# Receptance and gate projections with the own tokens as weights, keys and values with wide moving tiles, and norms through logarithm and exponential

**Profiler page.** The page is one execution under the profiler, slowest core; times in us unless marked ns, Lnnn a source line. Parts: engine busy times, 40 slices in busy tenths (PEclk is TensorE's granted clock), DMA queues, the critical chain, the costliest instruction groups (busy, mean ns, idle before and its releaser), DMA issues.

```text
span 844.2 us, 15120 instructions; the slowest of 8 cores (836.6 to 844.2 us)
## 1 busy us (share of the span) xinstructions
PE 724.8 (86%) x6814; PEld 448.3 (53%) x6814; DVE 255.5 (30%) x364; ACT 166.4 (20%) x271; POOL 48.8 (6%) x46
## 2 busy tenths in 40 slices
PE   4998989999999999999999999996766666666665
PEld 3888989779975555664465776432222122122111
DVE  3759677975322332113620242200000000000000
ACT  4374472021321211112200111210000000000000
POOL 0335413000000000000000000000000000000000
PEclk9999999999999999999999999999999999999999
DMA  8944444996578998899999999999999999999995
GB/s 275 340 159 150 160 152 158 290 331 241 181 235 264 314 341 299 281 341 341 342 346 338 334 342 343 344 336 337 338 346 341 330 344 341 346 324 346 344 346 187
DMA packets 34928, 250.07 MB, mean 296 GB/s; under 512 B 3952, under 2 KB 4080, under 8 KB 5040
## 3 DMA queue, kind: packets, MB, share of 16 engines
q1 hardware_dynamic: 34272, 246.14, 86.0%
q0 software_dynamic: 448, 2.88, 1.0%
q10 hardware_dynamic: 144, 0.08, 0.1%
HBM read 248.83 MB, written 0.26 MB: 295 GB/s over the span
## 4 chain that ended last, share of the span: by engine, by line
PE 58%; DMA 33%; DVE 6%; ACT 2%; issue 1%; SPq 0%; POOL 0%; DVEq 0%; ACTq 0%
PE st L467 21%; DMA ring<-in_panels 17%; PE st L439 7%; PE mb L496 7%; PE st L570 5%; DMA vT<-in_panels 4%; DMA ring<-in_out_panels 4%; DMA MTT<-in_panels 4%; DMA vecs<-in_out_panels 4%; PE st L805 3%; PE st L528 2%; PE st L529 2%; PE st L530 2%; PE st L450 2%; DVE wlo L1216 1%; PE mb L646 1%
## 5 line engine op out<-in xcount | busy, mean ns | idle before, releaser
L467 PE MATMUL st<-ring,vecs 128*64 128x512 f32 x336 | 80.5, 604 | 31.4 <-DMA ring<-in_panels 30.9
L528 PE MATMUL st<-xhi,whi 128*128 128x256 f32 x256 | 75.8, 296 | 7.9 <-DVE wlo L1216 5.7
L1541 DVE TENSOR_TENSOR chain<-st,vecs 128x256 f32<-128x256 f32 x11 | 4.7, 425 | 235.7 <-ACT vecs L1162 235.7
L529 PE MATMUL st<-xlo,whi 128*128 128x256 f32 x256 | 73.9, 289 | 0.0
L530 PE MATMUL st<-xhi,wlo 128*128 128x256 f32 x256 | 73.9, 289 | 0.0
L467 PE MATMUL st<-ring,hn 128*64 128x512 f32 x272 | 67.5, 607 | 0.0
L467 PEld LDWEIGHTS st<-ring,vecs 128*64 128x64 f32 x336 | 22.0, 136 | 79.1 <-issue 42.5
L439 PE MATMUL st<-hn,ring 128*128 128x256 f32 (+1 forms) x288 | 52.9, 346 | 11.2 <-DMA ring<-in_panels 11.2
L439 PEld LDWEIGHTS st<-hn,ring 128*128 128x128 f32 x288 | 46.2, 197 | 18.3 <-DMA ring<-in_panels 11.2
L528 PEld LDWEIGHTS st<-xhi,whi 128*128 128x128 f32 x256 | 50.4, 197 | 10.0 <-DVE wlo L1216 6.4
L876 ACT ACTIVATE by_tokens<-st,rs 128x512 f32<-128x512 f32 x23 | 15.8, 687 | 200.5 <-PE st L467 200.5
(11 more groups left out here) (328 smaller groups left out, 949.7 us busy)
## 6 DMA issues: line engine op xcount, KB each, us to landing
ring<-in_panels SPq DMA_DIRECT2D x133, 1024.0 KB, 15.4
vecs<-in_panels SPq DMA_DIRECT2D x25, 1024.0 KB, 25.5
MTT<-in_panels SPq DMA_DIRECT2D x14, 1024.0 KB, 30.8
kT<-in_panels SPq DMA_DIRECT2D x11, 1024.0 KB, 23.1
vT<-in_panels SPq DMA_DIRECT2D x11, 1024.0 KB, 22.0
hn<-in_panels SPq DMA_DIRECT2D x10, 1024.0 KB, 32.8
ring<-in_out_panels SPq DMA_DIRECT2D x7, 1024.0 KB, 34.0
gates<-in_panels SPq DMA_DIRECT2D x6, 1024.0 KB, 33.6
```

Source lines behind the costliest of these rows:

```text
L467: last = mm(b[halves[k % 2], :], tokens(k), w[:, k % KW * NC:(k % KW + 1) * NC], start=k < 2, stop=k >= kd - 2)
L528: mm(dst, w_hi, xhi[:, k, :], start=k == 0, stop=False)
L529: mm(dst, w_hi, xlo[:, k, :], start=False, stop=False)
```

**Starting point.**

| what | before |
|---|---|
| median of 3 runs | 845.5 us (844.84 to 862.77) |
| profiled execution | 846.32 us, its span 844.2 us |
| TensorE (PE) busy | 724.8 us, 86% |
| VectorE (DVE) busy | 255.5 us, 30% |
| ScalarE (ACT) busy | 166.4 us, 20% |
| HBM read | 248.83 MB, 295 GB/s over the span |
| chain that ended last | PE 58%, DMA 33%, DVE 6%, ACT 2% |

**Task.**

```python
hn = rms_norm(h, norm_mix[l])
proj = hn @ w_in[l]
q, k, v, p_rwkv, gates = jnp.split(proj, [...], axis=-1)
# in rwkv7_time_mix:
xs = p_rwkv + mu * (token_shift(p_rwkv) - p_rwkv)      # needs the token before
r, k, v, xw, xa, xg = jnp.split(xs, [...], axis=-1)
w = -jax.nn.softplus(-(w0 + jnp.tanh(xw) @ w2)) - 0.5
a = jax.nn.sigmoid(a0 + xa @ a2)
g = jax.nn.sigmoid(xg) @ g2
kk = (k * k_k).reshape(B, S, H, N)
kk = kk / jnp.maximum(jnp.sqrt(jnp.sum(kk * kk, axis=-1, keepdims=True)), 1e-12)
...
y = wkv7_scan(rh, decay, kh, vh, -kk, kk * ah)
```

**Change tried.** Four things. (1) `k` and `v`: tokens stationary (two blocks of 128), 512 weight columns moving, results copied by ScalarE and turned back by transposes. Four panels are loaded together, a quarter of each into each slot. (2) `xg` and `r` become narrow projections of the 64 own tokens; the one token before them is done on VectorE, which multiplies every weight row by that token's value and adds it up per partition (`last_token`, 48 instructions), and TensorE adds the partitions with a column of ones. The panel slots of `xg` and `r` are released only when VectorE is done with them too. (3) The first two gate chunks (8 panels) go ahead of `g2`, and fewer fillers are taken in the later WKV steps. (4) The keys' norm: `exp(-0.5 ln(x))` on ScalarE in place of a square root there and a reciprocal on VectorE; the unit keys come after the loop. Some VectorE work is placed at other quarters.

```diff
-         + ["aq"] * 8 + ["xg"] * 2 + ["r"] * 8 + ["g2"] + ["gates"] * 32 + ...
+         + ["aq"] * 8 + ["xg"] * 2 + ["r"] * 8 + ["gates"] * 8 + ["g2"] + ["gates"] * 24 + ...
-FILLS |= {"fv0": 3, "fv1": 3, "fv2": 3, "fv3": 3, "o": 4, "nrk": 1}
+FILLS |= {"fv0": 2, "fv1": 2, "fv2": 2, "fv3": 2, "o": 1, "nrk": 1}
-    FILLS |= {f"{n}_{_l}": 1 for n in ("x0", "x1", "x2", "x3", "z0", "z1", "z2", "z3")}
+    FILLS |= {f"{n}_{_l}": 1 for n in ("x0", "x1", "x2", "x3", "z0", "z2")}
...
+                if i in SPLIT:
+                    g, j = divmod(SPLIT.index(i), GROUP)
+                    four = a["panels"][SPLIT[GROUP * g]:SPLIT[GROUP * g] + GROUP]
+                    src = four[:, :, j * QW:(j + 1) * QW].rearrange("n p w -> p n w")
...
-                    for k in range(KD):
...
-                        mm(dst, w_hi, xhi[:, k, :], start=k == 0, stop=False)
-                        mm(dst, w_hi, xlo[:, k, :], start=False, stop=False)
-                        last = mm(dst, w_lo, xhi[:, k, :], start=False, stop=k == KD - 1)
+                for t in range(QUARTERS):
...
+                    for n in range(2):
+                        x_hi, x_lo = (x[:, k, n * P:(n + 1) * P] for x in (xhi, xlo))
+                        mm(b[n][:, :], x_hi, whi[:, t, :], start=k == 0, stop=False)
+                        mm(b[n][:, :], x_lo, whi[:, t, :], start=False, stop=False)
+                        last = mm(b[n][:, :], x_hi, wlo[:, t, :], start=False, stop=k == KD - 1)
...
-            def shifted_own(names, panels):
...
-                        last = mm(b[:, j % per * (CH + 1):(j % per + 1) * (CH + 1)], w[:, k * P:(k + 1) * P], with_last(k),
...
-            fillers = [shifted_own(["xg"], 2), shifted_own(["r0", "r1"], PAIRS), gate_lora(), narrow("gates", mine),
+            fillers = [gate_lora_in(), narrow("r", mine, turn_before=("xg", 0), turn_last=False),
+                       narrow("gates", mine, turn_before=("r", 1), turn_last=False, chunks=(0, 1)), gate_lora(),
+                       narrow("gates", mine, chunks=range(2, 8)),
...
-                go(A4, A4, ACT.Sqrt).then_inc(s["kk_root"], 1)
+                own.link(go(A4, A4, ACT.Ln))
+                go(A4, A4, ACT.Exp, scale=-0.5).then_inc(s["kk_root"], 1)
...
-                link(v_.reciprocal(A4[:, p, :], A4[:, p, :]))
...
+                    acc = split(own_last[name], tiles)
...
+                        ins = v_.scalar_tensor_tensor(acc, w, h_k, acc, MUL, ADD)
...
+                    if k % kw == kw - 1:
+                        ins.then_inc(s["prev_part"], 1)
+                        dve.wait_ge(s["prev_part"], PREV.index(i) + 1)
...
             merge(0, "ma0")
+            last_token(4)
             merge(0, "ma1")
+            last_token(4)
...
+            last_token(6)
             merge(0, "ma2")
+            last_token(6)
             merge(0, "ma3")
```

More of the change, by code:

```diff
@@ L75 @@
 SPLIT = sorted(AT_PANEL["k"] + AT_PANEL["v"])
+GROUP = 4
 X_PIECES = ((0, 4), (4, 8), (8, KD))
@@ L85 @@
 KW = PW // NC
+GW = PW // (2 * P)
 CHUNK0 = {}
@@ L125 @@
          + [f"mak{g}" for g in range(4)] + ["rot_q", "rot_k", "v_T"] + [f"fb{j}" for j in range(3)]
-         + ["sc0", "sc1"] + [f"fk{j}" for j in range(3)] + [f"fv{j}" for j in range(4)] + ["pT0", "pT1", "o"])
+         + ["xg_prev", "sc0", "sc1"] + [f"fk{j}" for j in range(3)] + [f"fv{j}" for j in range(4)]
+         + ["r_prev", "pT0", "pT1", "o"])
 for _l in range(1, LEVELS):
@@ L147 @@
         FILL_EVENTS.append((_n, _name, _c))
+        if (_name, _c) == ("gates", 1):
+            _n += 4
         if _name == "gates" and _c % 2:
@@ L162 @@
           AT_PANEL["xo"][-1] + 16]
+PREV = AT_PANEL["xg"] + AT_PANEL["r"]
 LATE = len(JOINS)
@@ L352, in _ @@
                 src = a["panels"][i] if i < SHARED else a["out_panels"][i - SHARED]
-                if i == PANELS - 1:
+                if i in SPLIT:
+                    g, j = divmod(SPLIT.index(i), GROUP)
+                    four = a["panels"][SPLIT[GROUP * g]:SPLIT[GROUP * g] + GROUP]
+                    src = four[:, :, j * QW:(j + 1) * QW].rearrange("n p w -> p n w")
+                    sp.dma_start(split(slot(i), GROUP), src).then_inc(panel_full[SLOT[i]], 16)
+                    continue
+                if i in PREV:
+                    n = 2 if i in AT_PANEL["xg"] else 4
+                    g, j = divmod(AT_PANEL["r"].index(i), 4) if n == 4 else (0, AT_PANEL["xg"].index(i))
+                    i0 = AT_PANEL["r"][4 * g] if n == 4 else AT_PANEL["xg"][0]
+                    src = a["panels"][i0:i0 + n][:, :, j * PW // n:(j + 1) * PW // n].rearrange("n p w -> p n w")
+                    sp.dma_start(split(slot(i), n), src).then_inc(panel_full[SLOT[i]], 16)
+                elif i == PANELS - 1:
                     sp.dma_start(slot(i)[:, 0:PW // 2], src[:, 0:PW // 2]).then_inc(s["last_half"], 16)
@@ L447, in turn @@
                 pe.wait_ge(s["raw_out"], n + 1)
-                for i in range(NC // CH):
+                for i in range((2 * P if name == "xg" else NC) // CH):
                     at = (c % 2) * NC // P + i // 2
@@ L452, in turn, with narrow @@
                 last.then_inc(s["turned"], 1)
-            def narrow(name, tokens, ready=None, turn_before=None, turn_last=True):
-                chunks, kd = NARROW[name]
-                for c in range(chunks):
+            def narrow(name, tokens, ready=None, turn_before=None, turn_last=True, chunks=None):
+                kd = NARROW[name][1]
+                for c in chunks or range(NARROW[name][0]):
                     b = use(f"{name}_raw{c}")
@@ L466, in narrow @@
                             ready(k)
-                        last = mm(b[halves[k % 2], :], tokens(k), w[:, k % KW * NC:(k % KW + 1) * NC], start=k < 2,
-                                  stop=k >= kd - 2)
+                        columns = four_wide(at.n - 1)[:, k % KW, :, :] if name == "r" else w[:, k % KW * NC:(k % KW + 1) * NC]
+                        last = mm(b[halves[k % 2], :], tokens(k), columns, start=k < 2, stop=k >= kd - 2)
                         if k % KW == KW - 1:
@@ L538, in _, with four_tiles @@
-            two_pairs("k0")
-            two_pairs("k1")
+            def four_tiles(g, j, b):
+                m = GROUP * g + j
+                at.n += 1
+                for t in range(QUARTERS):
+                    k = QUARTERS * j + t
+                    if t < QUARTERS - 1:
+                        pe.wait_ge(s["w_lo"], (QUARTERS - 1) * m + t + 1)
+                    else:
+                        pe.wait_ge(s["w_lo_pool"], m + 1)
+                    if g == 0:
+                        pe.wait_ge(s["xlo_ready"], k + 1)
+                    for n in range(2):
[3 more added lines that the diff above has]
+                        last = mm(b[n][:, :], x_hi, wlo[:, t, :], start=False, stop=k == KD - 1)
+                    last.then_inc(s["panel_used"] if t == QUARTERS - 1 else s["quarter_used"], 1)
@@ new lines, in turn_tiles @@
+            def turn_tiles(g):
+                for j in range(2):
+                    b = use(f"{'kkvv'[g]}{g % 2 * 2 + j}")
+                    for n in range(2):
+                        pe.wait_ge(s["kv_raw_out"], 2 * g + n + 1)
+                        for i in range(2):
+                            last = tr(b[:, i * S + n * P:i * S + (n + 1) * P], by_tokens[:, n, (2 * j + i) * P:(2 * j + i + 1) * P],
+                                      ident)
+                    last.then_inc(s["kv_turned"], 1)
@@ L540, in _ @@
+            raws = lambda g: (use(f"kv_raw{g}_0"), use(f"kv_raw{g}_1"))
+            b = raws(0)
+            four_tiles(0, 0, b)
+            pe.wait_ge(s["const_in"], 16)
+            pe.wait_ge(s["x_sum"], 3)
+            feature_sum("x_ss", ones, lambda j: x_squares[:, j, :], 4, S)
+            for j in range(1, GROUP):
+                four_tiles(0, j, b)
             w = take()
@@ L546, in _ @@
                     .then_inc(s["panel_used"] if p == PAIRS - 1 else s["lora2_done"], 1)
-            two_pairs("k2")
-            two_pairs("k3")
-            two_pairs("v0")
+            turn_tiles(0)
+            b = raws(1)
+            for j in range(GROUP):
+                four_tiles(1, j, b)
+            b = raws(2)
+            four_tiles(2, 0, b)
+            turn_tiles(1)
+            for j in range(1, GROUP):
+                four_tiles(2, j, b)
+            b = raws(3)
+            four_tiles(3, 0, b)
+            turn_tiles(2)
             for j in range(4):
@@ L553, in _ @@
                 mm(bk[:, :], ones_bd, k_squares[:, 2 * j:2 * j + 2, :], start=True, stop=True).then_inc(s["work_done"], 1)
-            for n in ("v1", "v2", "v3"):
-                two_pairs(n)
+            for j in range(1, GROUP):
+                four_tiles(3, j, b)
             pe.wait_ge(s["hn_ready"], KD)
@@ L560, in _, with gate_lora_in, last_sums @@
                 project(lambda i: b[:, j * P:(j + 1) * P], late)
+                if j == 0:
+                    turn_tiles(3)
```

(124 more changed lines are left out.)

104 lines of the change are left out of this document (52 added, 52 removed).

**Predicted.** The prediction took TensorE as the limit until about 245 us and the DMA at the end. Its terms, 19 + 5 + 3 - 4 = 23 us, nearly all passed on, gave 823 us, range 809 to 841 us.

**Effect.** New time over old: 1.0154, so slower.

The changed kernel is slower, by about 0.6%: of the two profiled executions, the changed one takes 851.55 us and the one before 846.32 us, 5.2 us more. The ratio formed over the executions is larger, 1.0154, 95% interval 1.0096 to 1.0212. It leaves out executions in which one die ran over 1% longer at a lower clock, and those over 1.5% above the same kernel's fastest. It does not compare like with like: in three of the changed kernel's executions in it (858.8 to 862.7 us) two cores had a granted clock near 0.95 and ran some 10 us longer than most others, while the kernel before has executions of 862.2 to 863.4 us that are not in it (its fastest took 844.84 and 845.5 us). So the size is less sure than the direction.

What follows compares the result with a forecast made beforehand.

Steps and rivals of the forecast that it cites:

- TensorE is the limit ahead of 245 us and the DMA at the end: Whole kernel: TensorE limits until about 245 us with the DMA half idle in two stretches; DMA limits at the end, 340 GB/s.
- a saving ahead is passed on: End of kernel: streaming cannot shorten but starts from bytes already moved, so TensorE's earlier savings count if panels come earlier.
- `r` and `xg` as narrow projections would save 19 us of TensorE: r and xg: 38.6 us fall away; 13.8 us for r, about 3.5 for xg and 2 for turning come.
- The prediction without VectorE's price: The forecast's savings without the loss from VectorE's added steps: 19 us, 5 us and 3 us.
- keys and values would bring an estimate of 5 us: Keys and values: 384 products of 512 columns replace 768 of 256, saving overhead per product against extra transposes; 5 us.
- eight reciprocals less on VectorE would bring 2 to 4 us: VectorE: eight reciprocals of 1.75 us leave, letting the merges start on time; 2 to 4 us gained.
- the sum just fits the shortened stage, at the price of merges that TensorE awaits: 3 to 5 us lost: VectorE's added work, set against 42.29 of 50 us busy from 150 to 200 us and 14.71 of 45 us afterwards.
- The 32 us of steps: VectorE: 32 added steps on 512 columns at 0.75 us and 16 shorter ones, an estimate of 32 us.
- The strongest way to the other side: VectorE's steps between merges hold panel slots, TensorE waits, DMA stalls; 30 us exposed gives about 853 us; no separate chance.
- 0.35: Whole kernel: the chance given to a time within 2% of the kernel before.
- the 0.05: Whole kernel: the chance given to being slower by over 2%.

**Why the prediction was wrong.**

It forecast 823 us, in a range of 809 to 841 us, against 845.5 us before, and the kernel got slower: 851.55 against 846.32 us in the profiled executions.

The main cause: the sum for the token before the own ones, 48 dependent steps on VectorE, was put between the merges of a stage in which TensorE waits for just these merges. In the trace after these steps take 22.5 us (30 on 512 columns), 7.2 us (15 on 256) and 1.3 us (three first ones). The stage from the first WKV product to the first product of the levels (the repeated block products that follow) went from 70.6 to 85.0 us. With the steps cut to nearly nothing, and all else of the change kept, the stage took 67.7 us and the kernel 847.1 against 860.9 us on its chip, 0.984; with the steps at full size but reading constants, so that they hold no panel slot, 81.5 us and 0.999; with the whole change, on a third chip, 84.4 us and 1.006. The steps thus cost some 2% of the kernel (0.984 against 1.006, each to the kernel before on its own chip), of which their time is the larger part and their hold on the panel slots the smaller.

Point by point:

- That TensorE is the limit ahead of 245 us and the DMA at the end, and that a saving ahead is passed on, was right: with the steps cut to nearly nothing, the first product with the state began some 13 us earlier than in the kernel with new keys, values and norms alone (330.2 against 343.1 us), and the end came 14 us earlier (847.1 against 861.4 us).
- That `r` and `xg` as narrow projections would save 19 us of TensorE was about right in size, but not all of it reached the end. The 32 matmuls of `r` start 0.233 us apart per record, 14.9 us where 13.8 us was forecast, those of `xg` take 3.8 us (3.5 us forecast), and the sums over partitions, some 1.5 us, had no term. With the steps cut, against the kernel with new keys, values and norms alone on the same chip, the stage was 2.9 us shorter, though eight and a half gate panels were done in it where two had been, the levels 9.3 us, and the last part 5 us: 17 us together, of which 14 us showed in the time of the slowest core. The prediction without VectorE's price had 27 us.
- That keys and values would bring an estimate of 5 us was wrong: alone, with the norms, they brought nothing (861.4 against 860.9 us). The products start every 0.23 us in place of twice 0.12 us, but TensorE still waits 6.6 us for VectorE's low parts (5.7 us before, and 2.1 us for GpSimd's), and turning the result is new work.
- That eight reciprocals less on VectorE would bring 2 to 4 us was wrong. VectorE did reach the first merge earlier, and then waited 5.6 us for the first product (1.4 us before): TensorE was the later one.
- **The step that failed** is "the sum just fits the shortened stage, at the price of merges that TensorE awaits: 3 to 5 us lost". The 32 us of steps were right (31.0 us measured); what they expose was sized at 4 us and is some 17 us of the stage, 13.8 us of them the steps' time and some 3 us their hold on the panel slots. The step set VectorE's busy time in two windows, 42.3 of 50 and 14.7 of 45 us, against its idle time. But that idle time was not free for these steps: it lay mostly behind 204 us, around attention scores and softmax (7.9, 2.2, 8.5 and 5.0 us), and the steps were put ahead of it in VectorE's order, 20 of them before the rotation's reciprocal and four behind each of the next four merges. VectorE then ran without a gap from 177.9 to 227 us, and TensorE, which takes only a fixed number of fillers ahead of each step and none ahead of the rotations, waited 4.9, 1.8 and 2.8 us there. Whether the same steps in those later idle times would have cost less was not run.
- The strongest way to the other side was named rightly ("TensorE waits at each merge and the DMA stalls"), with 30 us exposed and 853 us. Both halves of it happened, with about 17 us exposed. Its sum is off: 845.5 us less the 27 us of savings and with 30 us exposed is 848.5 us; 853 us adds the 30 us to a forecast that holds 4 us of them already. Either figure, like what was measured, lies within 2% of the kernel before, which was given 0.35; the 0.05 was for more than 2%.
- The clock wasn't thought of. The granted clock fell to 0.73 from 200 to 225 us behind TensorE's waits, a mean of the levels 1.2 and 2.4 GHz. It was a consequence and no cause: on the slowest core eight records took 3.68 us in place of 1.94 us, and still TensorE's next step that needs a bank from VectorE started 0.05 to 0.09 us behind VectorE's freeing of it, on every core. By "TensorE: Matmul & The Clock Gate" of the Trainium skill, Part 1, the gate follows how busy TensorE has been recently. The run with 13 extra matmuls ahead of the rotation agrees (0.93 in place of 0.73, and 879.5 against 877.3 us).

A wide step on VectorE costs what the trace of the kernel before had for the same operation (0.75 us): 751 ns for a multiply-add with two tensors on 512 columns, 486 ns for the first step, which reads one. "VectorE: DVE Perf Modes" of the Trainium skill, the perf-mode tier table, has `tensor_copy` and `tensor_scalar` on float32 in SBUF at twice the rate and `tensor_tensor` at the single rate (for 2048 elements). The trace agrees in direction, at a ratio of 1.5 for these lengths.

**What to carry to other kernels.**

Work moved to an engine that is idle on average is free only where that engine is idle in its own program order: follow the chain from the new step to the next thing that somebody waits for, and count every step ahead of that as exposed unless the waiting engine has other work queued. Filler work of a fixed number of steps, tuned to the old lengths, covers no longer wait: here TensorE stood idle in a stage in which it had been busy throughout. And a second reader of a streamed buffer delays the stream by its own lag, on top of its time: some 3 us of the stage here.

**What the runs showed of the hardware.**

- The lost clock cost next to nothing where TensorE was not the limit: at 0.73 from 200 to 225 us TensorE's step behind the slow ones started within 0.09 us of VectorE's freeing its bank, on all eight cores (within 0.36 us on another chip).
- Loads of a panel as four runs of 512 floats per partition in place of one of 2048 cost nothing that shows, in a stretch in which the DMA is half idle: the kernel with new keys, values and norms alone has 13,232 packets under 8 KB in place of 5,040, and takes 1.0005 of the kernel before. From 55 to 100 us its DMA share is 0.48 at 162 GB/s, before 0.41 at 146 GB/s. What such loads cost where the DMA is the limit was not run.
- A float32 matmul of 512 columns with a full 128x128 weight tile takes 0.95 us (28 of them 26.6 us, 56 records). Of the narrow ones, with 64 tokens stationary, four take 1.94 us (eight records).
- The same program takes different times: 844.8 to 863.4 us on one chip, 858.8 to 864.3 us on a second, 870.5 to 874.2 us on a third, there without one of 908.4 us. The stage in dispute differs little: 81.4 to 81.7 us over the cores of one chip with the hold taken away, and medians of 85.0 and 84.4 us for the changed kernel on two chips.
